# Difference attention: two probability maps mixed on VectorE ahead of one transpose and one product with v

### What is the reference?

```python
def diff_attention(q, k, v, slopes, lam, subln_g, lambda_init):
    # q, k: [B, H, 2, S, 32]; v: [B, H, S, 64]
    ...
        s = jnp.einsum('bhmcd,bhmsd->bhmcs', qc, k).astype(F32) * scale
        s = jnp.where(dist >= 0, s - slope * dist, -jnp.inf)
        p = jax.nn.softmax(s, axis=-1)
        w = p[:, :, 0] - lam * p[:, :, 1]
        return jnp.einsum('bhcs,bhsd->bhcd', w.astype(v.dtype), v)
```

### What does the change do?

For the difference heads VectorE now scales both unnormalised maps by their coefficients (the second with minus lambda in it) and adds them in place into `prob1[..., 0, ...]`, in two pieces (128 and 256 columns, for the two groups of 128 queries). TensorE waits for `diff_mixed` in place of `probs`, transposes one map and multiplies one map with v; ScalarE copies one map; VectorE's last step is one plain copy of 2x64 columns. VectorE's loop takes the coefficients, and with them the mixing, of pair `step - 1` before the bias of pair `step`. The three pairs of the first kind keep their two maps.

```diff
+        def maps(i):
+            return range(2) if i < H1 // 2 else range(1)
...
             def pair_turn(i):
-                pe.wait_ge(S["probs"], 4 * i + 4)
+                if i < H1 // 2:
+                    pe.wait_ge(S["probs"], 4 * i + 4)
+                else:
+                    pe.wait_ge(S["diff_mixed"], i - H1 // 2 + 1)
                 need(pe, "pt_ready", i)
-                for m in range(2):
+                for m in maps(i):
...
             def pair_values(i):
-                for m in range(2):
+                for m in maps(i):
...
             def pair_copy(i):
-                nc.scalar.copy(pT1[i % 2][:], banks[:, 2:4, 0:384]).then_inc(S["pt_ready"], 1)
+                n = len(maps(i))
+                nc.scalar.copy(pT1[i % 2][:, 0:n], banks[:, 2:2 + n, 0:384]).then_inc(S["pt_ready"], 1)
...
             def pair_coefs(i):
                     mark(v.tensor_scalar(second, second, stat[:, 61:62], None, ALU.mult), "coef", i + 1)
+                    both = [(prob1[:, i % 2, 0, lo:hi], prob1[:, i % 2, 1, lo:hi], 2 * t) for t, lo, hi in ((0, 0, P), (1, P, 3 * P))]
+                    for p0, p1, at in both:
+                        ins = v.tensor_scalar(p1, p1, coef2[:, i % 2, at + 1:at + 2], None, ALU.mult)
+                    link(ins)
+                    for p0, p1, at in both:
+                        ins = v.scalar_tensor_tensor(p0, p0, coef2[:, i % 2, at:at + 1], p1, ALU.mult, ALU.add)
+                    ins.then_inc(S["diff_mixed"], 1)
 
             def pair_add(i):
                 job_wait(dve, f"o{i}")
+                if i >= H1 // 2:
+                    oc = inst[i][0][6]
+                    v.tensor_copy(o1[:, :, oc:oc + 64], acc[:, i % 2, 0:P].rearrange("p (a d) -> p a d", a=2)).then_inc(S["attn_out"], 1)
+                    return
...
             for step in range(N_PAIR + 2):
+                if 1 <= step <= N_PAIR:
+                    pair_coefs(step - 1)
                 if step < N_PAIR:
                     pair_bias(step)
-                if 1 <= step <= N_PAIR:
-                    pair_coefs(step - 1)
                 if step >= 2:
                     pair_add(step - 2)
```

More of the change, by code:

```diff
@@ L292 @@
 x_ready ot_ready y_ready gmix_raw gmix_ready rhs_ready u_ready wT_ready state_ready gdn_out gdn_sum gdn_std gdn_normed
-both_biased both_max both_probs both_pt both_coef both_out cmp_biased cmp_arg cmp_probs cmp_pt cmp_out yT_ready mixed ple_ready sig_done ple_gated final zeroed""".split()
+diff_mixed both_biased both_max both_probs both_pt both_coef both_out cmp_biased cmp_arg cmp_probs cmp_pt cmp_out yT_ready mixed ple_ready sig_done ple_gated final zeroed""".split()
 def build(nc, x_tm, x_fm, p_fm, stream, consts, cols, big_rows, small_rows, out, const_at):
@@ L2041, in pair_add @@
                         src, factor = acc[:, i % 2, P * m + 64 * tok:P * m + 64 * tok + 64], coef2[:, i % 2, 2 * tok + m:2 * tok + m + 1]
[L2042 to L2049, removed]
+                        last = v.tensor_scalar(o1[:, tok, oc:oc + 64], src, factor, None, ALU.mult)
+                last.then_inc(S["attn_out"], 1)
             v.memset(stat[:, 63:64], 0.0).then_inc(S["warmed"], 1)
```

### What does the profiler show before the change?

One profiled execution on the slowest core, in us unless ns is written; L12 is line 12 of the kernel. 1 busy time (PEld: TensorE's weight loads), 2 busy tenths in 40 slices (PEclk: granted clock), 3 DMA queues, 4 the chain that ended last, 5 costly groups with the idle time before them and its releaser, 6 DMA issues.

```text
span 1146.2 us, 22303 instructions
## 1 busy us (share of the span) xinstructions
PE 1091.9 (95%) x8008; PEld 1022.1 (89%) x8008; DVE 507.7 (44%) x915; ACT 623.5 (54%) x1002; POOL 911.1 (79%) x700
## 2 busy tenths in 40 slices
PE   6999998999999999999999799899999989999986
PEld 6999997998998998999998789899999789999975
DVE  2423113202456545421136546785765346555553
ACT  5444444654667856444444765544675565555564
POOL 7899996999664696999998599565445788999974
PEclk9999999999999998999999899999998999999988
DMA  7966665566442365665666366244233565666642
GB/s 253 335 200 200 192 188 162 167 201 203 129 130 89 114 203 165 201 196 191 187 186 196 92 206 197 94 130 129 75 93 120 176 193 167 196 187 192 193 147 73
DMA packets 52629, 193.37 MB, mean 169 GB/s; under 512 B 5840, under 2 KB 6096, under 8 KB 51920
## 3 DMA queue, kind: packets, MB, share of 16 engines
q1 hardware_dynamic: 50976, 184.57, 52.1%
q10 hardware_dynamic: 1584, 7.81, 1.9%
HBM read 191.31 MB, written 1.05 MB: 168 GB/s over the span
## 4 chain that ended last, share of the span: by engine, by line
POOL 51%; issue 27%; PE 18%; ACT 2%; DVE 1%; POOLq 1%; DMA 0%; DVEq 0%; SPq 0%; ACTq 0%
POOL weights_low L507 51%; PE banks L538 10%; PE acc L538 8%; ACT tmp L1508 1%; POOLq L510 0%; PE banks L663 0%; DMA ring<-in_stream 0%; ACT weights_high L1262 0%; POOLq L504 0%; DVE xs L1941 0%; DVE xs L1966 0%; DVE acc L1938 0%; ACT stat L1512 0%; ACT acc L1748 0%; DVE res L1954 0%
## 5 line engine op out<-in xcount | busy, mean ns | idle before, releaser
L507 POOL TENSOR_TENSOR weights_low<-ring,weights_high 128x512 fp32r<-128x512 f32 x696 | 910.8, 1339 | 218.3 <-ACT weights_high L1262 214.3
L1262 ACT CAST weights_high<-ring 128x1024 fp32r<-128x1024 f32 x348 | 360.5, 1047 | 229.8 <-PE banks L538 122.0
L538 PE MATMUL banks<-xT_high,weights_high 128*128 128x256 f32 x1296 | 360.0, 278 | 0.0
L538 PE MATMUL banks<-xT_low,weights_high 128*128 128x256 f32 x1296 | 359.0, 277 | 0.0
L538 PE MATMUL banks<-xT_high,weights_low 128*128 128x256 f32 x1296 | 359.0, 277 | 0.0
L538 PEld LDWEIGHTS banks<-xT_low,weights_high 128*128 128x128 f32 x1296 | 243.9, 188 | 2.3
L538 PEld LDWEIGHTS banks<-xT_high,weights_high 128*128 128x128 f32 x1296 | 243.3, 188 | 2.9 <-issue 0.2
L538 PEld LDWEIGHTS banks<-xT_high,weights_low 128*128 128x128 f32 x1296 | 243.7, 188 | 0.0
L538 PE MATMUL acc<-xT_high,weights_high 128*128 128x256 f32 x384 | 108.3, 295 | 10.3 <-POOL weights_low L507 10.1
L1790 DVE TENSOR_TENSOR hf<-act_buf,banks 128x256 f32<-128x256 f32 x40 | 16.8, 421 | 227.7 <-ACT act_buf L1288 212.6
L538 PE MATMUL acc<-weights_high,hT_high 128*128 128x512 f32 x264 | 104.0, 394 | 2.0 <-issue 1.1
(11 more groups left out here) (350 smaller groups left out, 1571.7 us busy)
## 6 DMA issues: line engine op xcount, KB each, us to landing
ring<-in_stream SPq DMA_DIRECT2D x348, 512.0 KB, 3.6
rows<-in_big_rows ACTq DMA_DIRECT2D x3, 1024.0 KB, 6.3
rows<-in_big_rows ACTq DMA_DIRECT2D x3, 512.0 KB, 4.2
cst<-in_consts ACTq DMA_DIRECT2D x1, 1411.0 KB, 9.6
gates<-in_x_fm SPq DMA_DIRECT2D x2, 512.0 KB, 5.1
xs<-in_x_tm ACTq DMA_DIRECT2D x1, 1024.0 KB, 6.8
out<-xs SPq DMA_DIRECT2D x4, 256.0 KB, 2.1
p_in<-in_p_fm ACTq DMA_DIRECT2D x1, 256.0 KB, 2.6
```

The lines of the kernel that those rows point to most:

```text
L507: last = nc.gpsimd.tensor_tensor(wlo[:, slot, hs], ring[:, slot, hs], whi[:, slot, hs].bitcast(F32), ALU.subtract)
L538: ins = nc.tensor.matmul(o, lhsT, rhs, start=start, stop=stop, **kw)
L1262: nc.scalar.copy(whi[:, ch % RING, :], ring[:, ch % RING, :]).then_inc(S["hi_ready"], 1)
```

### How fast was the old version?

| what | value |
|---|---|
| median time | 1148.29 us |
| span of the profiled execution | 1146.2 us |
| TensorE matmul busy | 1091.9 us (95%), 8008 instructions |
| VectorE busy | 507.7 us (44%), 915 instructions |
| ScalarE busy | 623.5 us (54%), 1002 instructions |
| GpSimd busy | 911.1 us (79%), 700 instructions |
| chain that ended last, by engine | GpSimd 51%, issue 27%, TensorE 18%, ScalarE 2%, VectorE 1% |

### What happened to the run time?

The edit cost 1.1% of the run time.

The changed kernel took 1163.51 us (median of 4 runs, 1162.24 to 1164.88) against 1148.97 us before (median of 4): ratio 1.0112, 95% interval 1.0095 to 1.0128. The ratio is an estimate of its own and not the quotient of the two medians. By it the kernel is 12.9 us slower (10.9 to 14.7 us); the medians are 14.5 us apart, and the two profiled executions 14.1 us (1160.3 against 1146.2 us). The forecast was 1147.3 us, with a range of 1143.5 to 1151.0 us.

What follows compares the result with a forecast made beforehand. TensorE was taken to set the pace: 6.3 us saved, less some 4 us of waits and 1 to 1.5 us for held-up scalings, leaves about 1 us gained. Forecast 1147.3 us, range 1143.5 to 1151.0 us.

Steps and rivals of the forecast that it cites:

- The saving on TensorE: Six difference heads: half the transposes and half the product passes with v go, 1.05 us a head, 6.3 us in all.
- The lengths of the undisturbed operations: VectorE's mixing: two scalings and two multiply-adds over 128 and 256 columns, some 1.5 us for the four.
- The waits from order alone: Transposes wait for mixing behind addition and layer-norm piece, or on the single-gate circle; some 4 us of 6.3 us lost.
- I take a further 1 to 1.5 us off for scalings that are held up: VectorE's scalings: one of 2 columns took 0.23 us once, 0.77 us another time; 1 to 1.5 us more lost.
- The strongest way to the other side: Mixing nearer 3 us a head, TensorE waiting 1.7 us for 1.05 us saved: about 1152 us; no chance of its own.

### Why was the prediction wrong?

The prediction said: TensorE is saved 6.3 us (three transposes and three products a head, six heads); some 4 us of it are lost to waits for VectorE's mixing, and another 1 to 1.5 us because some scalings are held up; what remains is a gain of about 1 us, to 1147.3 us. Measured were 1163.51 us against 1148.97 us before, a loss of 12.9 us by the ratio and of 14.5 us by the medians.

**The main cause.** VectorE's row between TensorE's product with v and the mixed map (addition, layer-norm piece, coefficients, mixing) became longer than TensorE's work over the same circle, and it was stretched by waits for GpSimd on SBUF. TensorE waited 12.0 us for the mixed maps in all, and its clock fell behind three of the waits. With the four mixing operations left out the kernel took 1144.06 us, 4.7 us faster than before; with all kept but the second map of five heads placed in PSUM, so that no mixing operation of theirs had more than one input in SBUF, it took 1151.98 us against 1149.29 us before (ratio 1.0004). The attention stretch of the profile had grown by 12.1 us, from 71.4 to 83.5 us; with the map in PSUM it was back at 73.2 us. So some 10 us of the 12.1 us hung on the collisions: TensorE's waits fell by 6.6 us (from 12.0 to 5.4), and some 3.4 us of clock came back, reckoned as below.

**The saving on TensorE: right, a little large.** 6.3 us forecast; without the mixing, 5.6 us less in the stretch and 4.7 us less in the whole.

**The lengths of the undisturbed operations: right.** Mixing was put at 1.5 us a head; where no burst of GpSimd met it, it took 0.55 + 0.75 = 1.3 us.

**The waits from order alone: the right place, sized too small.** 4 us of 6.3 us were to be lost. With the mixing undisturbed in five heads TensorE still waited 5.4 us, and the stretch was 1.8 us above that of before, 7.4 us above that of the kernel without mixing. The layer-norm pieces are the most of this: with them taken ahead of the addition as well, 6.0 us came back, part of it because one piece (2.0 to 1.2 us) and the first head's mixing (2.3 to 1.3 us) then missed GpSimd's bursts. In the three heads behind a piece VectorE was to be 0.5 to 1 us late; with collisions TensorE waited 2.6, 2.7 and 2.1 us there.

**The step that failed: "I take a further 1 to 1.5 us off for scalings that are held up".** The row was there (0.77 in place of 0.23 us for a scaling of two columns), and it was priced as it stood, for one small operation. But what it shows is that a VectorE operation of this kind waits out the GpSimd instruction that it meets, whether it works on 2 or on 256 columns: the 2 columns took up to 1.2 us in place of 0.23, a scaling of 256 columns up to 1.39 us in place of 0.35, about 1 us more in both. The multiply-adds, with two inputs in SBUF, were not counted at all, and reached 2.78 us for a pair. A head's mixing took 2.3 to 3.4 us in place of 1.3; over six heads the scalings came to 9.2 and the multiply-adds to 8.5 us, 17.8 us (rounded) against 7.8 us. So this term was 10.0 us of VectorE time and not 1 to 1.5 us, and every one of the six heads met a burst. The wait is also not independent of the rest: ScalarE casts weights right behind its exponentials and read-outs, GpSimd's burst follows the casts, and VectorE's row falls into the burst. With bias and maxima put ahead of the mixing again, which lengthens the row by 2.0 us, the kernel took 1157.41 us, less than the 1163.51 us: five of six mixings then fell between the bursts. That was luck of position and no cure, as TensorE still waited 10.2 us for the mixed maps.

**What was left out: the clock.** Behind three of TensorE's six waits (of 2.7, 2.1 and 2.1 us) the granted clock fell to 1.2 GHz for a time; three spans of 4 us show 0.64, 0.65 and 0.57. A gate projection took 4.1 us (323.94 to 328.04 us) in place of 2.7 us at 2.4 GHz (326.80 to 329.53 us before the change). The missing share of the clock, added over 300 to 364 us in spans of 4 us, comes to some 5 us, and with it the sum closes: 12.0 us of waiting, less 5.6 us saved, plus some 5 us of clock make 11 to 12 us against the 12.1 us by which the stretch grew. The other 2 us between the two profiled executions lie outside it, and their cause is open. The Trainium skill, "TensorE: Matmul & The Clock Gate", section "What's actually happening", says that the clock is held by activity and falls after idleness; the trace agrees, though one wait of 2.6 us and the shorter ones of 0.9 and 1.6 us had no such fall behind them. With the second map in PSUM the same head's wait, again 2.6 us, did have one (0.57 over 4 us).

**The strongest way to the other side** had been named: mixing of nearer 3 us a head, since every scaling is held up. That is what happened (3.0 us on average), but it was priced at 1152 us, too low for two reasons that the profile shows: TensorE's wait came to 2.0 us a head and not 1.7, and the clock was left out.

**What a wait hides.** With the mixing run at its place but on a spent buffer, its result unused and the transposes free of it, the kernel still took 1155.76 us. There VectorE's long row delays the next pair's bias, that delays the exponentials, and ScalarE, in program order, reads the gate tile out behind them; TensorE then waited 4.8 us for that tile to be read out. The wait for the mixed map was only the tighter of two circles through the same VectorE row.

### What carries over to other kernels?

Before moving work from TensorE to VectorE, follow the circle that VectorE's program order makes (who waits for it, and what else it does first), and compare its length with TensorE's work over one turn. Price each VectorE instruction that has two SBUF inputs, or is a scaling from SBUF to SBUF, at its own length plus up to one GpSimd instruction (about 1 us here) if GpSimd works in SBUF at that time; an operand in PSUM, or a place between the bursts, took that away here. Even with both edits, the map in PSUM and the layer-norm pieces ahead of the addition, the kernel was only some 2 us faster than before (1147.72 against 1149.32 us), of the 6.3 us that were taken off TensorE. Short TensorE waits can cost more than their length, since they may cost the clock as well.

### What did the runs show of the hardware?

- A VectorE scaling or multiply-add that meets GpSimd in SBUF takes about 1 us longer, whatever its own size; GpSimd's instruction takes 1.26 us. Two scalings in a row took 1.26 us (128 columns) and 1.37 us (256 columns), where the pair takes 0.55 us alone, and two multiply-adds 1.35 and 1.48 us, where the pair takes 0.75 us. A scaling of 2 columns took up to 1.2 us.
- GpSimd is held up in its turn. A layer-norm piece with two inputs in SBUF that began at 317.86 us kept its 1.21 us, and the GpSimd instruction that began at 317.87 us took 2.34 us. Such a piece that began second took 2.0 to 2.2 us.
- The same multiply-add with one of its two inputs in PSUM was never held up in five heads (348 and 475 ns on average for 128 and 256 columns), nor was a scaling inside PSUM (360 and 483 ns). Maxima over SBUF (1.01 us a pair) and the bias with its input in PSUM (0.95 us) kept their length, inside bursts too.
- TensorE's clock fell behind waits of 2.1 and 2.7 us, but not behind each wait of that length.
